# First weight block and first token quarter in halves, split a k tile at a time, with the other token quarters issued without a wait

## The edit

- Block 0 is loaded as two halves (512 KB each) with the parameters between them, on ScalarE's queue. Token quarter 0 is loaded as two halves, with the row indices between them, on SyncE's queue.
- Quarters 1 to 3 are issued right behind, without waiting for block 0. The loads behind them (own tokens, constants, small weights) now wait until weight block 3 has landed.
- ScalarE and VectorE split the first two k tiles of block 0 one at a time, and TensorE multiplies each as its parts come, in another order of the three products. The splits of blocks 1 and 2 have the next token quarter's split between their halves.
- VectorE zeroes the warming tile first. The warming products go from 4 to 3, with one of half width behind them once the first half block has landed. Slot 3 is zeroed by GpSimd in the stream of loads, not by VectorE.

```diff
@@ -76,7 +76,7 @@
 SCRATCH = 2048
 
 
-DVE_ZEROES, ACT_ZEROES, POOL_ZEROES = (1, 2, 3), (4,), (5, 6, 7, 8, 9, 10)
+DVE_ZEROES, ACT_ZEROES, POOL_ZEROES = (1, 2), (4,), (5, 6, 3, 7, 8, 9, 10)
 
 
 FFN = 6
@@ -107,7 +107,7 @@
 
 BUSY, OWN_STEPS = 4, 86
 OWN_BUSY, OWN_CMP = 58, 16
-WARM = 4
+WARM = 3
 NSA_LEAD, NSA_EACH, AHEAD = 1, 3, 6
 CMP_BLOCKS = 2 * CMP_LEN * CMP_HIDDEN // SB
 CMP_FROM = 20
@@ -398,9 +398,7 @@
 
 
             slot, held, _ = PLACES[n]
-            if n == 0:
-                eng.wait_ge(S["first_landed"], 16)
-            else:
+            if n:
                 eng.wait_ge(S[f"landed{slot}"], 16 * (held + (slot != 0)))
 
         def by_tile(t, u=0, f=4):
@@ -424,12 +422,16 @@
             def quarter(c):
                 sp.dma_start(x_T[:, 4 * c:4 * c + 4, :], x_rows[c]).then_inc(S[f"xT_landed{c}"], 16)
 
-            quarter(0)
-            sp.dma_start(par[:, :], params).then_inc(S["par_landed"], 16)
+            def wait_block(n):
+                slot, held, _ = PLACES[n]
+                sp.wait_ge(S[f"landed{slot}"], 16 * (held + 1))
+
+            sp.dma_start(x_T[:, 0:2, :], x_rows[0, :, 0:2 * SEQ]).then_inc(S["xT_first"], 16)
             sp.dma_start(row_index[:, :], rows).then_inc(S["rows_landed"], 16)
-            sp.wait_ge(S["first_landed"], 16)
+            sp.dma_start(x_T[:, 2:4, :], x_rows[0, :, 2 * SEQ:4 * SEQ]).then_inc(S["xT_landed0"], 16)
             for c in range(1, 4):
                 quarter(c)
+            wait_block(3)
             sp.dma_start(h_own_T[:, :, :], own_rows).then_inc(S["own_T_landed"], 16)
             sp.dma_start(const_first[:, :], consts[:, 0:FIRST]).then_inc(S["const_landed"], 16)
             sp.dma_start(ws[:, :, :], wsmall).then_inc(S["ws_landed"], 16)
@@ -595,9 +597,22 @@
                 name, b = KV_STREAM[s // KV_BLOCKS], s % KV_BLOCKS
                 pair = take_kv(name) if b == 0 else kv_bank[KV[name] % 2]
                 next_block()
+                if s == 0:
+                    for k in range(2):
+                        pe.wait_ge(S["first_h_hi"], k + 1)
+                        for m, (w, h) in enumerate(((w_hi[0], h_hi), (lower_half(0, 0), h_hi), (w_hi[0], h_lo))):
+                            if m == 1:
+                                pe.wait_ge(*((S["first_w_lo"], 1) if k == 0 else (S["lo_ready"], 1)))
+                            if m == 2:
+                                pe.wait_ge(S["first_h_lo"], k + 1)
+                            for f in range(4):
+                                end = nc.tensor.matmul(pair[f // 2][:, f % 2 * SEQ:(f % 2 + 1) * SEQ],
+                                                       w[:, k * COL + f * P:k * COL + (f + 1) * P], h[:, k, :],
+                                                       start=k == 0 and f % 2 == 0 and m == 0, stop=False)
+                    end.then_inc(S["kv_half_done"], 1)
                 if s < KV_BLOCKS:
                     pe.wait_ge(S["h_lo_ready"], s + 1)
-                for half in range(2):
+                for half in range(1 if s == 0 else 0, 2):
 
                     pe.wait_ge(S["lo_ready"], 2 * s + half + 1)
                     w_up, w_low = w_hi[half], lower_half(s, half)
@@ -791,6 +806,8 @@
             for _ in range(WARM):
                 nc.tensor.matmul(tp[1][:, :], attn[:, 0, 0:P], attn[:, :, :].rearrange("p t q -> p (t q)"), start=True,
                                  stop=True)
+            pe.wait_ge(S["first_landed0"], 16)
+            nc.tensor.matmul(tp[1][:, 0:SEQ], attn[:, 0, 0:P], attn[:, 0, :], start=True, stop=True)
 
             def token_sums():
 
@@ -930,20 +947,38 @@
                 return t.rearrange("p f s -> p (f s)")
 
 
-            act.dma_start(ring[0][:, :], wstream[0]).then_inc(S["first_landed"], 16)
+            act.dma_start(ring[0][:, 0:SB // 2], wstream[0, :, 0:SB // 2]).then_inc(S["first_landed0"], 16)
+            act.dma_start(par[:, :], params).then_inc(S["par_landed"], 16)
+            act.dma_start(ring[0][:, SB // 2:SB], wstream[0, :, SB // 2:SB]).then_inc(S["first_landed1"], 16)
             for n, s in enumerate(ACT_ZEROES):
                 act.wait_ge(S["dve_zeroed"], n + 1)
                 nc.scalar.activation(ring[s][:, :], ring[DVE_ZEROES[n]][:, :], ACT.Copy).then_inc(S["act_zeroed"], 1)
             act.wait_ge(S["par_landed"], 16)
             nc.scalar.activation(root_junk[:, :], par[:, 0:1], ACT.Square)
 
+            def upper_tile(k):
+                return nc.scalar.activation(h_hi[:, k, :], x_T[:, k, :], ACT.Copy,
+                                            scale=par[:, C_GMIX + k:C_GMIX + k + 1])
+
             def upper_parts(c):
 
                 act.wait_ge(S[f"xT_landed{c}"], 16)
-                for k in range(4 * c, 4 * c + 4):
-                    end = nc.scalar.activation(h_hi[:, k, :], x_T[:, k, :], ACT.Copy,
-                                               scale=par[:, C_GMIX + k:C_GMIX + k + 1])
+                for k in range(4 * c + (2 if c == 0 else 0), 4 * c + 4):
+                    end = upper_tile(k)
                 end.then_inc(S["h_hi_ready"], 1)
+
+            def first_split():
+
+                act.wait_ge(S["first_landed0"], 16)
+                nc.scalar.activation(w_hi[0][:, 0:COL], ring[0][:, 0:COL], ACT.Copy).then_inc(S["first_w_hi"], 1)
+                act.wait_ge(S["xT_first"], 16)
+                upper_tile(0).then_inc(S["first_h_hi"], 1)
+                nc.scalar.activation(w_hi[0][:, COL:2 * COL], ring[0][:, COL:2 * COL], ACT.Copy).then_inc(
+                    S["hi_ready"], 1)
+                upper_tile(1).then_inc(S["first_h_hi"], 1)
+                act.wait_ge(S["first_landed1"], 16)
+                nc.scalar.activation(w_hi[1][:, :], ring[0][:, SB // 2:SB], ACT.Copy).then_inc(S["hi_ready"], 1)
+                upper_parts(0)
 
             def squares(c):
 
@@ -957,11 +992,12 @@
                 root(slice(0, 3))
                 act.wait_ge(S["rs_ready"], 1)
 
-            def split(s):
+            def split(s, halves=(0, 1)):
 
                 slot = PLACES[PLACE["kv", s]][0]
-                wait_landed(act, PLACE["kv", s])
-                for half in range(2):
+                if 0 in halves:
+                    wait_landed(act, PLACE["kv", s])
+                for half in halves:
                     if s:
 
                         if half:
@@ -1051,9 +1087,15 @@
 
 
             for s in range(STEPS):
-                if s < KV_BLOCKS:
-                    upper_parts(s)
-                split(s)
+                if s == 0:
+                    first_split()
+                    upper_parts(1)
+                elif s < KV_BLOCKS - 1:
+                    split(s, (0,))
+                    upper_parts(s + 1)
+                    split(s, (1,))
+                else:
+                    split(s)
                 if s < KV_BLOCKS:
                     squares(s)
                 if s == 5:
@@ -1204,19 +1246,34 @@
             def zero(s):
                 nc.vector.memset(ring[s][:, :], 0.0).then_inc(S["dve_zeroed"], 1)
 
-            zero(DVE_ZEROES[0])
             nc.vector.memset(attn[:, :, :], 0.0).then_inc(S["attn_zeroed"], 1)
-            for s in DVE_ZEROES[1:]:
+            for s in DVE_ZEROES:
                 zero(s)
             dve.wait_ge(S["par_landed"], 16)
 
+            def lower_tile(k):
+                return nc.vector.scalar_tensor_tensor(h_lo[:, k, :], x_T[:, k, :], par[:, C_GMIX + k:C_GMIX + k + 1],
+                                                      f32(h_hi[:, k, :]), ALU.mult, ALU.subtract)
+
             def lower_parts(c):
 
                 dve.wait_ge(S["h_hi_ready"], c + 1)
-                for k in range(4 * c, 4 * c + 4):
-                    ins = nc.vector.scalar_tensor_tensor(h_lo[:, k, :], x_T[:, k, :], par[:, C_GMIX + k:C_GMIX + k + 1],
-                                                         f32(h_hi[:, k, :]), ALU.mult, ALU.subtract)
+                for k in range(4 * c + (2 if c == 0 else 0), 4 * c + 4):
+                    ins = lower_tile(k)
                 ins.then_inc(S["h_lo_ready"], 1)
+
+            def first_split():
+
+                lower = lower_half(0, 0)
+                for k in range(2):
+                    cols = slice(k * COL, (k + 1) * COL)
+                    dve.wait_ge(*((S["first_w_hi"], 1) if k == 0 else (S["hi_ready"], 1)))
+                    nc.vector.tensor_tensor(lower[:, cols], ring[0][:, cols], f32(w_hi[0][:, cols]),
+                                            ALU.subtract).then_inc(S["first_w_lo" if k == 0 else "lo_ready"], 1)
+                    dve.wait_ge(S["first_h_hi"], k + 1)
+                    lower_tile(k).then_inc(S["first_h_lo"], 1)
+                split(0, (1,))
+                lower_parts(0)
 
             def fold(c):
 
@@ -1432,9 +1489,15 @@
 
 
             for s in range(STEPS):
-                if s < KV_BLOCKS:
-                    lower_parts(s)
-                split(s)
+                if s == 0:
+                    first_split()
```

(9 more changed lines are left out.)

## The program it belongs to

```python
h = rms_norm(x, g_mix[l])                # (256, 2048)
z = h @ w_in[l]                          # 2048 x IN_WIDTH, f32
gq, gk, gv, gr, glr, nq, nkv, ngate, mgate = jnp.split(z, split_points, axis=-1)
o_gla = gla_mixer(gq, gk, gv, gr, glr, ...)
o_nsa = nsa_mixer(nq, nkv, ngate, ...)
x = x + (gate_a * (o_gla @ w_proj_gla[l]) + gate_b * (o_nsa @ w_proj_nsa[l])) @ w_out[l]
h = rms_norm(x, g_ffn[l])
x = x + (silu(h @ w_ffn_gate[l]) * (h @ w_ffn_up[l])) @ w_ffn_down[l]
return rms_norm(x, g_final)
```

## Baseline

| | |
|---|---|
| time, median of 3 runs | 847.52 us (844.52 to 887.21) |
| profiled execution, its own time | 846.43 us |
| its span, slowest core (3) | 844.6 us |
| spans of the working cores 1, 3, 5, 7 | 840.7, 844.6, 841.9, 842.1 us |
| spans of cores 0, 2, 4, 6 | 766.9, 768.1, 767.7, 767.6 us |
| TensorE busy | 761.2 us, 90% of the span |
| VectorE, ScalarE, GpSimd busy | 202.5, 144.3, 243.6 us |
| bytes by DMA, mean rate | 331.29 MB, 392 GB/s |
| chain that ended last | PE 63%, DMA 34%, issue 1%, ACT 1%, DVE 1% |

### One profiled run, no edit

How to read it: one execution, slowest core, us unless ns; L and a number is a source line. 1 busy time by engine, 2 the same in 40 slices (tenths; PEclk the granted TensorE clock), 3 DMA queues, 4 the chain that set the end, 5 groups by cost and what they waited for, 6 DMA issues and landing times.

```text
span 844.6 us, 9538 instructions; the slowest of 8 cores (766.9 to 844.6 us)
## 1 busy us (share of the span) xinstructions
PE 761.2 (90%) x4156; PEld 392.9 (47%) x4156; DVE 202.5 (24%) x309; ACT 144.3 (17%) x213; POOL 243.6 (29%) x235
## 2 busy tenths in 40 slices
PE   5899999999999999999999999997877777877875
PEld 4776756666766665656344433332222223422221
DVE  5653572421353232331333210100000000000001
ACT  4532452121121132321242100200000000000000
POOL 6723443423224333442211122222122122112100
PEclk9999999999999999999999999999999999999998
DMA  7999999988869999999999999999999999999993
GB/s 210 421 421 414 367 382 372 401 357 315 336 262 375 394 365 386 398 427 426 431 428 424 365 400 428 430 433 431 428 430 434 431 428 430 431 431 428 431 431 158
DMA packets 34468, 331.29 MB, mean 392 GB/s; under 512 B 4085, under 2 KB 4213, under 8 KB 5754
## 3 DMA queue, kind: packets, MB, share of 16 engines
q0 software_dynamic: 31824, 321.93, 92.4%
q1 hardware_dynamic: 2458, 7.70, 2.6%
q10 hardware_dynamic: 144, 1.05, 0.5%
HBM read 330.13 MB, written 0.52 MB: 391 GB/s over the span
## 4 chain that ended last, share of the span: by engine, by line
PE 63%; DMA 34%; issue 1%; ACT 1%; DVE 1%; SPq 0%; DVEq 0%; POOLq 0%; ACTq 0%
PE bank L588 33%; DMA double<-wpairs,row_index 32%; PE bank L618 15%; PE bank L610 5%; PE bank L722 2%; PE bank L633 2%; DMA ring<-wstream,row_index 1%; PE bank L760 1%; PE bank L785 1%; DMA row_index<-rows 1%; PE bank L532 1%; PE bank L770 1%; PE bank L708 0%; PE bank L782 0%; PE bank L680 0%
## 5 line engine op out<-in xcount | busy, mean ns | idle before, releaser
L474 POOL DMA_INDIRECT ring<-wstream,row_index x135 | 146.3, 1084 | 234.7 <-PE bank L618 128.3
L588 PE MATMUL bank<-double,f_T 128*64 128x512 f32 (+1 forms) x768 | 160.4, 562 | 35.8 <-DMA double<-wpairs,row_index 35.8
L494 POOL DMA_INDIRECT double<-wpairs,row_index x86 | 85.4, 993 | 317.1 <-PE bank L588 249.2
L588 PE MATMUL bank<-ring,h_own_T 128*64 128x512 f32 x576 | 128.7, 596 | 0.0
L618 PE MATMUL bank<-h_hi,w_hi 128*128 128x256 f32 x384 | 112.5, 293 | 9.2 <-DVE ring_lo L1279 9.2
L588 PEld LDWEIGHTS bank<-double,f_T 128*64 128x64 f32 x768 | 53.8, 136 | 137.8 <-issue 89.6
L1279 DVE TENSOR_TENSOR ring_lo<-ring,w_hi 128x1024 fp32r<-128x1024 f32 x64 | 77.9, 1224 | 156.0 <-ACT w_hi L972 153.0
L618 PE MATMUL bank<-h_lo,w_hi 128*128 128x256 f32 x384 | 109.8, 286 | 0.0
L618 PE MATMUL bank<-h_hi,ring_lo 128*128 128x256 f32 x384 | 109.6, 285 | 0.0
L972 ACT ACTIVATE w_hi<-ring 128x1024 fp32r<-128x1024 f32 x64 | 67.3, 1056 | 238.2 <-PE bank L618 182.6
L588 PE MATMUL bank<-double,act_T 128*64 128x512 f32 x352 | 80.6, 599 | 25.4 <-DMA double<-wpairs,row_index 25.4
(11 more groups left out here) (182 smaller groups left out, 557.2 us busy)
## 6 DMA issues: line engine op xcount, KB each, us to landing
ring<-wstream,row_index POOLq DMA_INDIRECT x135, 9.6
x_T<-x_rows SPq DMA_DIRECT2D x4, 512.0 KB, 7.0
h_tok<-x_all SPq DMA_DIRECT2D x2, 1024.0 KB, 13.0
double<-wpairs,row_index POOLq DMA_INDIRECT x86, 38.7
ring<-wstream ACTq DMA_DIRECT2D x1, 1024.0 KB, 8.3
h_own_T<-own_rows SPq DMA_DIRECT2D x1, 512.0 KB, 13.7
ws<-wsmall SPq DMA_DIRECT2D x1, 512.0 KB, 18.4
w_gate_sb<-w_gate SPq DMA_DIRECT2D x1, 512.0 KB, 22.2
```

Of the source, the lines that this page charges most:

```text
L474: nc.gpsimd.indirect_dma_start(ring[PLACES[n][0]][:, :], None, stream_rows, bass.IndirectOffsetOnAxis(ap=row_index[:, 0:1], axis=0), eleme ...
L494: nc.gpsimd.indirect_dma_start(double[d][:, :], None, pair_rows, bass.IndirectOffsetOnAxis(ap=row_index[:, 0:1], axis=0), element_offset=m ...
L588: end = nc.tensor.matmul(acc_of(name)[j * T:(j + 1) * T, 0:width], stationary(name, k, j), w[:, i * width:(i + 1) * width], start=k == 0 a ...
```

## On the chip

Run time went down by 0.6%.

| | before | after |
|---|---|---|
| time, median of 5 runs | 845.62 us | 840.78 us |
| ratio, 95% interval | | 0.994 (0.9923 to 0.9958) |
| profiled execution, its own time | 846.43 us | 840.78 us |
| its span, slowest core | 844.6 us (core 3) | 839.0 us (core 7) |
| spans of cores 1, 3, 5, 7 | 840.7, 844.6, 841.9, 842.1 us | 838.2, 836.8, 838.3, 839.0 us |

The ratio is worth 5.1 us (3.6 to 6.5) of 845.62 us: a small gain, clear of the noise, within the 2% band. The four working cores took 842.3 us before and 838.1 us after, on the mean of the profiled executions. Each kernel also has executions in which one die shows a lower granted clock and which take several per cent longer (911.85 us for the kernel after); the ratios leave these out.

What follows compares the result with a forecast made beforehand. TensorE was taken to bound the kernel up to about 400 us, the loads behind it. From 847.5 us, -7 (block 1), -1 (splits) and +1.5 (zeroing, slow products) gave -6.5 us, so 841 us, range 835.5 to 847 us.

Steps and rivals of the forecast that it cites:

- block 1's landing decides: At the kernel's start: the landing of block 1, expected near 15.5 us, sets what is gained, as block 1 holds the next step.
- an early first product is worth nothing without it: At block 0: the first product starts near 9 us, 5 us earlier, worth nothing while block 1 holds the next step.
- its way to a slower end: Kernel's start: unheld quarters crowd block 0's second half and block 1, held own tokens stop VectorE; steady run late, 849 us.
- Block 1's load: Ahead of the steady run: issued near 6.5 us, 3 to 4 us earlier, landing near 15.5 us, 7 us earlier.
- Splits between halves: At the kernel's start: the splits put between halves may save 1 us more.
- Slow first products and GpSimd's zeroing: At the kernel's start: slot 3's zeroing on GpSimd and slow first products give back 1 to 2 us, summed as +1.5.
- The shift was kept whole: From steady run to end: what TensorE's steady run starts earlier reaches the end whole, if the loads keep their lead.
- The fear that the held own tokens would stop VectorE: At step 3: own tokens, held until block 3 has landed, stop VectorE and the splits behind it for some 5 us.

## Review

### Why the prediction came out right, and which terms were off

The change made the kernel 5.1 us faster (ratio 0.994, interval 0.9923 to 0.9958), 840.78 us against 845.62 us, and 841 us had been predicted. The main cause is that TensorE's steady run (its products without a gap worth naming) starts some 4 us earlier, because two things move together, on the mean of the working cores: the products of the first weight block are over at 18.2 us instead of 21.9, and the second block (block 1) is there at 18.0 us instead of 22.1. Neither alone is worth much. With the new order of the loads alone the kernel took 844.04 us (ratio 0.9983), with the new splits and products alone 847.38 us (1.0018). The two effects, 1.4 us of gain (1 - 0.9983, of 845 us) and 1.5 us of loss, do not add up to 5.1; the two parts wait for each other. The warming products and the zeroing of slot 3, which the change also moves, were not tried by themselves.

- **The loads carry the gain only if TensorE is free.** The prediction said that block 1's landing decides, and that an early first product is worth nothing without it. The first product came at 9.2 us instead of 14.2, as predicted. That it is worth nothing without block 1 holds: with the early products alone, TensorE was idle for 5.7 to 6.9 us until block 1 came. That block 1 alone decides is one-sided. With the loads alone block 0's products started at 17.21 us on the slowest core, later than before, since the second half of the first token quarter landed at 12.4 us beside all that was now sent with it; they ended at 24.51 us, and block 1 started when it had before. On the one core where that half landed early, at 9.3 us, the loads alone brought the low-rank products, the first behind five weight blocks, forward by 3.8 us. The prediction named that crowding as its way to a slower end. It did occur. Splitting the first two k tiles one at a time is what takes most of it off the path: half of block 0's products need only the two first halves. They still stop for 0.3 to 3.2 us between the halves, and yet block 0 is over 5.9 us earlier than with the loads alone (18.2 us against 24.1).

- **Block 1's load.** Predicted: issued 3 to 4 us earlier, landed near 15.5 us, 7 us earlier. Measured: split at 18.0 us instead of 22.1 (means of the working cores), 4.1 us earlier. This is the term that was mis-sized, and most of the miss is in when the load was issued: at 8.2 to 9.2 us, 8.7 on the mean, against 10.4 before, so 1.7 us earlier and not 3 to 4. The load itself took 8.7 to 9.8 us from issue to split, 9.3 on the mean, with 1.5 MB of token quarters in flight; from 6.5 to 15.5 us the prediction had 9. The issue waits for the row indices. They have only 256 KB ahead of them on their own queue, but the other queue's 1 MB moves beside them. The Trainium skill has the rule behind this in "DMA: Bandwidth & Descriptors", section "Queues, rings and completion order": each DMA engine takes turns between the queues that have work. The trace agrees: between 2 and 7 us the two queues moved side by side, 0.40 MB on the one with the indices and 0.74 MB on the other (slowest core). So the indices took 6.1 to 7.1 us to land with 256 KB ahead of them on their queue, against 7.8 to 7.9 us with 564 KB before: more than half the bytes less, and only 0.7 to 1.8 us.

- **The hold and the missing wait both count.** With the own tokens, constants and small weights not held until block 3 had landed, the kernel took 843.54 us (0.9979), and block 1 was split 2.4 us later, 1.6 us of it because its load took longer. With the quarters waiting for block 0 again it took 844.8 us (0.9993). There ScalarE's order hurts: it splits quarter 1 ahead of block 1, so a late quarter holds up block 1's split. The transfers show what the missing wait fills: between 5 and 10 us the working cores moved 195 to 239 GB/s with the wait and 245 to 322 without, between 10 and 20 us 274 to 310 and 390 to 397 (235 to 249 before).

- **Splits between halves, predicted 1 us.** With the old order of those splits TensorE was idle for 1.19 us ahead of block 3, with the change for 0.27 to 0.29 us ahead of block 4: 0.9 us. The kernel before had idled 0.95 us there, so against it the gain is 0.7 us. Right in size. The time, 841.52 us with the old order, is not clear of the change's.

- **Slow first products and GpSimd's zeroing, predicted 1 to 2 us given back.** Here the chain of waits and the window of 20 to 30 us of core 3 count, and then the same window of core 7, the slowest, both after the change (the third figure from the end is the granted clock):
```profile
20.12 3.11 PE bank L633 x24
...
23.23 8.91 PE bank L633 x72
```
```profile
20.00:30.00 10.00, 9.88 (x80) 9.70 (x81) 8.00 (x12) 7.54 (x11) 7.63 (x6) 1.00 1.01 360
```
```profile
20.00:30.00 10.00, 9.53 (x58) 9.56 (x59) 5.65 (x11) 6.16 (x10) 7.62 (x7) 0.68 1.01 355
```
  Core 3 needed 12.0 us for blocks 1 and 2, core 7 needed 14.32 us, with its products at 0.41 us each in the time line for the first 5.7 us and at 0.28 us behind that. Core 3 had idled for 1.54 us ahead of block 1, cores 1, 5 and 7 for 2.2 to 2.9 us. That is the granted clock: between 20 and 30 us it was 1.00 on core 3 and 0.68 on core 7, a mean of its two levels (2.4 and 1.2 GHz). Core 3 had had its low stretch before that: 0.66 between 15 and 20 us, where core 7 had 0.95. The Trainium skill names the same two states in "TensorE: Matmul & The Clock Gate", Part 1, and says that the low one is the default, which activity releases. The trace agrees on the levels: products that took 0.41 us each at the low one took 0.28 us at the high one. With products of zeros in the gap the 96 products took 11.67 to 11.69 us on all four cores, which shows that the idle gap brings the slow products; but that filler took 4.29 us, longer than the gap, and the kernel took 843.61 us. The length of the gap alone does not tell which core is hit: with the old order of the splits, a core that idled 2.44 us ahead of block 1 took 6.00 us for it, and one that idled 2.02 us took 7.49. Nor is the slow stretch new: before, three of the four cores took 7.3 to 7.5 us for block 1 and one 6.0. So the slow clock cost the slowest core some 2.3 us against core 3, but against the kernel before it cost only 0.5 us more on the mean (blocks 1 and 2 took 12.8 us before and 13.3 after). With the 0.7 us from the splits that leaves almost nothing: from block 1's first product to the low-rank products it was 32.2 us before and 32.1 us after. GpSimd's zeroing of slot 3 was not tried by itself; nothing on the chain waited for block 3.

- **The shift was kept whole.** Products at 481.06 us before stood at 477.36 us after, between 200 and 400 us the DMA moved 370 and 371 GB/s, and the working cores' spans fell by 4.2 us on the mean for 4.3 us of earlier low-rank products. The 5.1 us is of the slowest core of each run, and 4.2 lies in its interval of 3.6 to 6.5 us, so no further cause is needed. The fear that the held own tokens would stop VectorE did not come true: in the chain after, they are scaled at 37.14 us with no wait ahead.

The sum of the prediction was -7 - 1 + 1.5 = -6.5 us from 847.5 us. Measured at the low-rank products, in the same terms, it was -4.1 for block 1, -0.7 for the splits and +0.5 for the slow products, -4.3 us; the median of before over five runs, 845.62 us, lies 1.9 us below the 847.5 us from which the sum started. The time of 841 us was hit to 0.2 us by luck: a gain that was taken too large was set against a base that was too high.

### What to carry to other kernels

A kernel's start is a race of several chains that meet, here the first block's products and the second block's landing. Moving one of them alone gains at most the slack of the other, so list all that must be ready for the second step, and judge a change by the later of them. A load that is sent earlier can take bandwidth from the one in front of it; here it paid only once the work in front could start on a part. Where a gap on TensorE is left, look at the clock behind it: here a core with 1.4 us more of gap was 2.7 us later once the first blocks were done. And one profiled execution of each kernel is thin ground for a difference of 1 us at a kernel's start: two kernels with the same loads had their first product 1.8 us apart.

### What the runs showed of the hardware

- The landing of a transfer of 0.5 KB varies much once the transfers behind it are sent without a wait. The indexed load that waits for it was issued within 0.1 us on the four working cores before (10.36 to 10.46 us), but at 8.22 to 9.21 us after, at 8.69 to 10.65 us with the new loads alone, and at 9.28 to 11.19 us with the splits not put between the halves, where the loads were those of the change.
- The granted clock makes cores of one execution differ more than the transfers do: block 1 started at 20.12 us on core 3 and 20.47 us on core 7, and the low-rank products at 50.9 and 53.6 us.
- An idle gap of TensorE can be followed by a stretch at the lower clock, and its length alone does not settle it. In the kernel before and the one with the old order of the splits, behind 1.5 to 1.9 us of idle time blocks of 48 products took 6.0 us, behind 2.02 us 7.5 us, behind 2.44 us on another core 6.0 us again, and behind 2.8 to 3.2 us 7.3 to 7.5 us.
- Five f32 products of 128x512 take ten rows and 4.29 us in the trace.
